# A hybrid decoder layer on eight cores: values and keys loaded by pattern, output stored from ScalarE's queue, one weight tile at a time for the first rows, denominator hops on GpSimd's queue

## What was changed

Seven things are changed.

- First rows (block 0): all eight row tiles of the first column half come first, then those of the second; the norm steps are spread to suit. The weight tiles are requested after the row tiles 2, 4 and 6 instead of two at once. VectorE prepares its small constants after the block instead of ahead of it, and TensorE waits for the constants' load alone.
- The store of values waits for each of the 16 copies and the set of ones.
- In attention ScalarE copies the accumulator after both exponentials of a step, instead of between them.
- Keys and values of the pair after next are issued by pattern: stride 16 as soon as that pattern's slots are free, then keys, then stride 4, then stride 1.
- The denominator hops are issued by GpSimd, in between the output weights.
- In the output stage ScalarE issues the stores, and SyncE only the residuals; the residual ring has 6 tiles in place of 3, the result ring 4 in place of 2.
- The reload of the normed rows for block 3 is split into eight parts, between residual tiles 8 to 22.

```diff
-    otb, po = region([("xr", 3, [128, 512], F32), ("ot", 2, [128, 512], F32)], pa)
+    otb, _ = region([("xr", 6, [128, 512], F32), ("ot", 4, [128, 512], F32)], pa)
...
     def norm_steps(bg, i, slot):
-        if i == 0:
-            count = 1 if slot < 15 else 0
-        else:
-            count = slot % 2 if i < 3 else 0
-        for _ in range(count):
+        if slot % 2 if 0 < i < 3 else i == 0 and slot % 2 == 0:
             next(bg, None)
+
+    def first_steps(bg, cb, tt):
+        if tt < 7 if cb == 0 else tt % 2:
+            next(bg, None)
+
+    def v_order(i):
+        return [(cb, tt) for cb in range(2) for tt in range(8)] if i == 0 else [(cb, tt) for tt in range(8) for cb in range(2)]
...
@@ kv_pe (kv_act, kv_dve and kv_sp follow the same order)
-        for tt in range(8):
+        for n, (cb, tt) in enumerate(v_order(i)):
             e.wait_ge(*P.done(("tr", 8 * i + tt, 0)))
             e.wait_ge(*P.done(("tr", 8 * i + tt, 1)))
-            for cb in range(2):
-                if i == 0 and tt == 0:
-                    e.wait_ge(*kv_w_in[cb].at())
-                key, b = ("v", blk, cb, tt), (2 * tt + cb) % 6
...
+            if i == 0 and tt == 0:
+                e.wait_ge(*kv_w_in[cb].at())
+            key, b = ("v", blk, cb, tt), n % 6
...
@@ attn_act
-                if h == 0 and k >= LAG and (k - LAG) % 3 == 2:
-                    hp, c, _ = step_of(k - LAG)
...
+            if k >= LAG and (k - LAG) % 3 == 2:
+                hp, c, _ = step_of(k - LAG)
...
@@ attn_sp (load_v16, load_v4 and load_v1 are the parts of the former load_v)
         for hp in range(8):
-            i = hp % 2
-            for h in range(2):
-                e.wait_ge(*P.done(("o", blk, hp, h, 1)))
-                row = 64 - h
-                e.dma_start(out=atb["den"][i][:, h, :], in_=acc_of(hp, h)[row:row + 1, :].rearrange("o (p x) -> o p x", x=8)
-                            ).then_inc(*(den_in.tick(blk, hp) if h else den_in.tick(blk, hp, 0)))
             if hp + 2 < 8:
+                for h in range(2):
+                    e.wait_ge(*pv_made.at(blk, 6 * hp + 3, h))
+                load_v16(hp + 2)
+                for h in range(2):
+                    e.wait_ge(*P.full(("s", blk, 6 * hp + 5, h)))
                 load_k(hp + 2)
-            e.wait_ge(*rden_made.at(blk, hp))
-            e.dma_start(out=d_s[2 * i:2 * i + 2].rearrange("h o (p x) -> (o p) h x", x=8),
-                        in_=atb["rden"][i][:]).then_inc(*den_out.tick(blk, hp))
+                for h in range(2):
+                    e.wait_ge(*pv_made.at(blk, 6 * hp + 4, h))
+                load_v4(hp + 2)
             if hp + 2 < 8:
-                load_v(hp + 2, 0)
-            if hp:
-                e.wait_ge(*mixb_made.at(blk, hp - 1, 1))
-            e.wait_ge(*den_out.now())
-            for h in range(2):
-                e.dma_start(out=atb["inv"][64 * h:64 * h + 64, :], in_=d_s[2 * i + h].partition_broadcast(64)
-                            ).then_inc(*(inv_in.tick(blk, hp) if h else inv_in.tick(blk, hp, 0)))
-            if hp + 2 < 8:
-                load_v(hp + 2, 1)
+                for h in range(2):
+                    e.wait_ge(*P.done(("o", blk, hp, h, 1)))
+                load_v1(hp + 2)
+
+    def attn_pool(e, blk, hp):
+        i = hp % 2
+        for h in range(2):
+            e.wait_ge(*P.done(("o", blk, hp, h, 1)))
+            row = 64 - h
+            e.dma_start(out=atb["den"][i][:, h, :], in_=acc_of(hp, h)[row:row + 1, :].rearrange("o (p x) -> o p x", x=8)
+                        ).then_inc(*(den_in.tick(blk, hp) if h else den_in.tick(blk, hp, 0)))
+        e.wait_ge(*rden_made.at(blk, hp))
+        e.dma_start(out=d_s[2 * i:2 * i + 2].rearrange("h o (p x) -> (o p) h x", x=8),
+                    in_=atb["rden"][i][:]).then_inc(*den_out.tick(blk, hp))
+        if hp:
+            e.wait_ge(*mixb_made.at(blk, hp - 1, 1))
+        e.wait_ge(*den_out.now())
+        for h in range(2):
+            e.dma_start(out=atb["inv"][64 * h:64 * h + 64, :], in_=d_s[2 * i + h].partition_broadcast(64)
+                        ).then_inc(*(inv_in.tick(blk, hp) if h else inv_in.tick(blk, hp, 0)))
...
@@ out_act: the stores of the former out_sp, issued by ScalarE after attn_act
+    def out_act(e, blk):
+        for n in range(32):
+            e.wait_ge(*P.done(("out", blk, n)))
+            for h in range(2):
...
     def out_sp(e, blk):
+        for h in range(2):
+            e.wait_ge(*P.full(("s", blk, 47, h)))
+        for n in range(32):
+            if n >= 6:
+                e.wait_ge(*P.done(("out", blk, n - 6)))
+            for h in range(2):
...
+                e.dma_start(out=otb["xr"][n % 6][64 * h:64 * h + 64, :],
+                            in_=xe[rows, n // 8 * 512:n // 8 * 512 + 512]).then_inc(*xr_in[n % 6].tick(*key))
+            if blk == 2 and n >= 8 and n % 2 == 0 and n < 24:
+                if n == 8:
+                    e.wait_ge(*P.full(("bg", 2, 7, 1)))
+                j = n - 8
+                e.dma_start(out=hTA[:, j:j + 2], in_=h_s[:, j:j + 2]).then_inc(*(h_in.tick() if n == 22 else h_in.tick(n)))
...
@@ tensor
-            e.wait_ge(*vec05_made.at())
+            e.wait_ge(*consts_in.at())
...
@@ gpsimd
             for n, kind in enumerate(("v", "v", "k", "k")):
-                if n >= 2:
-                    e.wait_ge(*x_in[0].at(3 * n - 3))
+                if n:
+                    e.wait_ge(*x_in[2 * n % 3].at(2 * n))
...
             for n, (stage, blk, kind, i) in enumerate(loads):
+                if kind == "out" and i in (1, 2):
+                    for hp in range(4 * i - 4, 3 * i + 1):
+                        attn_pool(e, blk, hp)
+                if kind == "out" and i == 3:
+                    attn_pool(e, blk, 7)
```

More of the change, by code:

```diff
@@ L294, in build_once @@
     mixb_made = sg.make("mixb_made")
-    xr_in = [sg.make(f"xr_in{i}", 16) for i in range(3)]
+    xr_in = [sg.make(f"xr_in{i}", 16) for i in range(6)]
     ot_made = sg.make("ot_made")
-    ot_out = [sg.make(f"ot_out{i}", 16) for i in range(2)]
+    ot_out = [sg.make(f"ot_out{i}", 16) for i in range(4)]
     loads = []
@@ L411, in kv_pe @@
                 next(bg)
-        for tt in range(8):
+        for n, (cb, tt) in enumerate(v_order(i)):
             e.wait_ge(*P.done(("tr", 8 * i + tt, 0)))
             e.wait_ge(*P.done(("tr", 8 * i + tt, 1)))
-            for cb in range(2):
-                if i == 0 and tt == 0:
-                    e.wait_ge(*kv_w_in[cb].at())
-                key, b = ("v", blk, cb, tt), (2 * tt + cb) % 6
[L419 to L425, removed]
+            if i == 0 and tt == 0:
+                e.wait_ge(*kv_w_in[cb].at())
+            key, b = ("v", blk, cb, tt), n % 6
+            for s in P.take(key, b):
+                e.wait_ge(*s)
+            for c in range(16):
+                m = e.matmul(bank(b), lhsT=H[:, c, tt * 128:(tt + 1) * 128], rhs=wkv[cb][:, c, :],
+                             start=(c == 0), stop=(c == 15))
+            m.then_inc(*P.filled(key))
+            if i == 0:
+                first_steps(bg, cb, tt)
+            elif cb == 1:
+                norm_steps(bg, i, tt)
         def proj(hp, half):
@@ L461, in kv_act @@
                 next(bg)
[L462 to L465, removed]
-                    e.wait_ge(*v_stored.at(ORDER[i - 1]))
[L467 to L472, removed]
+        for cb, tt in v_order(i):
+            if i == 0:
+                first_steps(bg, cb, tt)
+            elif cb == 0:
+                norm_steps(bg, i, tt)
+            if cb == 0:
+                if tt == 0 and i:
+                    e.wait_ge(*v_stored.at(ORDER[i - 1]))
+                key = ("v", blk, 0, tt)
+                e.wait_ge(*P.full(key))
+                e.copy(out=kvb["vnat"][:, tt, 0:4, :, 0:64],
+                       in_=bank(P.unit(key)).rearrange("p (g h e) -> p g h e", h=2, e=64)).then_inc(*P.freed(key))
         for hp in range(8):
@@ L494, in kv_dve @@
         if i == 0:
-            e.memset(ones_v, 1.0).then_inc(*ones_set.tick(0, 0))
-            e.wait_ge(*ones_set.now())
-            e.tensor_scalar(out=ones_v, in0=ones_v, scalar1=flag[:, 0:1], scalar2=None, op0=ALU.mult).then_inc(*ones_set.tick(0))
             for _ in range(3):
                 next(bg)
[L500 to L509, removed]
+        for cb, tt in v_order(i):
+            if i == 0:
+                first_steps(bg, cb, tt)
+            elif cb == 0:
+                norm_steps(bg, i, tt)
+            if cb == 1:
+                if tt == 0 and i:
+                    e.wait_ge(*v_stored.at(ORDER[i - 1]))
+                if tt == 0 and i in (0, 2):
+                    e.memset(ones_v, 1.0).then_inc(*(ones_set.tick(2) if i else ones_set.tick(0, 0)))
+                if tt == 0 and i == 0:
+                    e.wait_ge(*consts_in.at())
+                    e.wait_ge(*ones_set.now())
+                    e.tensor_scalar(out=ones_v, in0=ones_v, scalar1=flag[:, 0:1], scalar2=None,
```

(93 more changed lines are left out.)

## What the kernel has to compute

```python
h = rms_norm(x, norm_g)                                   # D_MODEL 2048
z = h @ w_in
a_val, a_glu, a_gate, q, k, v, b_gate = split(z)          # 1024 columns each
u = a_val * sigmoid(a_glu)
u = silu(layer_norm(causal_depthwise_conv(u, conv_w, conv_b), ...))   # width 31
y_a = (u @ conv_pw_w + conv_pw_b) * silu(a_gate)
q, k = rms_norm(q per head), rms_norm(k per head)         # 16 heads of 64
# (window, dilation) in (128,1), (512,4), (2048,16): causal band of 128 keys by stride,
# the three outputs mixed by their softmax denominators
o = dilated_attention_mixture(q, k, v)
y_b = o * silu(b_gate)
return x + concat([y_a, y_b]) @ w_out
```

## Baseline

| what | before |
|---|---|
| time, median of 3 runs | 1894.76 us (1893.62 to 1900.21) |
| profiled execution, own time | 1897.2 us |
| its span, slowest of 8 cores (core 1) | 1895.7 us |
| spans of the eight cores | 1873.3 to 1895.7 us |
| TensorE busy | 1623.1 us (86%) |
| VectorE busy | 693.9 us (37%) |
| ScalarE busy | 643.8 us (34%) |
| mean granted TensorE clock of the cores | 0.953 to 0.958 |
| TensorE's scores (L971) awaiting ScalarE's exponentials | 42.2 us in 49 waits |
| residuals (xr, from xe) in the chain that ended last | 7% of the span |
| one value tile (16 matmuls of 512 columns) in the chain | 3.45 us |
| DMA busy share, slices 24 to 26 of 40 (output of block 2) | 7, 9, 8 tenths |

### One profiled run, no edit

How to read it: one execution, slowest core, us unless ns; L and a number is a source line. 1 busy time by engine, 2 the same in 40 slices (tenths; PEclk the granted TensorE clock), 3 DMA queues, 4 the chain that set the end, 5 groups by cost and what they waited for, 6 DMA issues and landing times.

```text
span 1895.7 us, 27929 instructions; the slowest of 8 cores (1873.3 to 1895.7 us)
## 1 busy us (share of the span) xinstructions
PE 1623.1 (86%) x10912; PEld 834.2 (44%) x10912; DVE 693.9 (37%) x803; ACT 643.8 (34%) x808; POOL 39.2 (2%) x39
## 2 busy tenths in 40 slices
PE   1799999999999899859885878949999589868898
PEld 1355444444444455423553533425555234545443
DVE  1334333231023343432564631133433515546422
ACT  2347344252231111562564600001113833646200
POOL 0000000000000000000000000000000000000000
PEclk9899999999999899989998999979999899989999
DMA  9987354510671707549468579852536594676486
GB/s 203 176 195 164 73 122 124 156 52 17 113 111 24 112 24 109 95 118 177 73 129 148 106 190 204 189 116 42 95 65 106 119 171 73 138 134 138 92 202 175
DMA packets 236529, 230.84 MB, mean 122 GB/s; under 512 B 113904, under 2 KB 195824, under 8 KB 231792
## 3 DMA queue, kind: packets, MB, share of 16 engines
q1 hardware_dynamic: 166976, 157.28, 34.6%
q0 software_dynamic: 68272, 71.60, 25.5%
q10 hardware_dynamic: 1152, 0.16, 0.1%
HBM read 253.80 MB, written 46.66 MB: 159 GB/s over the span
## 4 chain that ended last, share of the span: by engine, by line
PE 52%; DMA 18%; ACT 10%; DVE 7%; issue 6%; SPq 5%; another core or an unknown queue 1%; ACTq 0%; DVEq 0%; POOLq 0%
PE PP L574 14%; PE PP L422 12%; PE PP L435 9%; DMA xr<-xe 7%; ACT pt L1038 3%; PE PP L656 3%; DMA vt<-v_s 3%; PE PP L602 3%; PE PP L990 2%; PE PP L971 2%; DMA wbuf<-w_in 2%; SPq L1217 2%; PE PP L881 2%; PE PP L1006 2%; PE PP L391 2%
## 5 line engine op out<-in xcount | busy, mean ns | idle before, releaser
L574 PE MATMUL PP<-hT,wbuf 128*128 128x512 bf16 x1536 | 342.0, 384 | 28.9 <-DVE ot L1188 21.4
L1038 ACT ACTIVATE pt<-PP 128x1024 bf16<-128x1024 f32 x192 | 189.7, 1024 | 186.6 <-PE PP L971 126.2
L1165 PE MATMUL PP<-wbuf,mixT 128*128 128x512 bf16 x1024 | 232.6, 390 | 23.1 <-DVE ot L1188 12.6
L574 PEld LDWEIGHTS PP<-hT,wbuf 128*128 128x128 bf16 x1536 | 151.5, 99 | 211.2 <-issue 39.3
L1065 DVE TENSOR_TENSOR pt<-pt,masks 128x1024 bf16<-128x1024 bf16 x192 | 131.8, 691 | 150.5 <-ACT pt L1038 148.4
L1165 PEld LDWEIGHTS PP<-wbuf,mixT 128*128 128x128 bf16 x1024 | 101.6, 100 | 153.2 <-issue 41.1
L990 PE MATMUL PP<-pt,vt 128*128 128x128 bf16 (+2 forms) x1728 | 109.2, 219 | 37.8 <-DMA vt<-v_s 31.9
L1006 PE MATMUL PP<-hT,wbuf 128*128 128x512 bf16 x512 | 133.5, 395 | 2.0 <-DVE mixT L839 2.0
L422 PE MATMUL PP<-wbuf,hTB 128*128 128x512 bf16 x512 | 116.1, 387 | 17.3 <-DMA wbuf<-w_in 17.3
L693 ACT ACTIVATE th<-PP 128x1024 f32<-128x1024 f32 x16 | 16.4, 1025 | 323.8 <-PE PP L574 323.8
L881 PE MATMUL PP<-hT,wbuf 128*128 128x512 bf16 x512 | 117.9, 385 | 9.7 <-DVE mixT L919 9.7
(11 more groups left out here) (94 smaller groups left out, 1644.8 us busy)
## 6 DMA issues: line engine op xcount, KB each, us to landing
wbuf<-w_in POOLq DMA_DIRECT2D x23, 2048.0 KB, 20.6
xt<-xe SPq DMA_DIRECT2D x64, 512.0 KB, 7.3
wbuf<-w_out POOLq DMA_DIRECT2D x8, 2048.0 KB, 18.5
xr<-xe SPq DMA_DIRECT2D x128, 128.0 KB, 3.6
out<-ot SPq DMA_DIRECT2D x128, 128.0 KB, 2.5
kTw<-kT_s SPq DMA_DIRECT2D x16, 768.0 KB, 5.6
v_s<-vnat SPq DMA_DIRECT2D x8, 1056.0 KB, 11.8
vt<-v_s SPq DMA_DIRECT2D x16, 528.0 KB, 7.2
```

The source lines that it names most:

```text
L574: m = e.matmul(pair(key)[:, half * 512:half * 512 + 512], lhsT=wb[:, ck, (c % 4) * 128:(c % 4) * 128 + 128], rhs=hTA[:, ck, half * 512:hal ...
L1038: e.activation(out=atb["pt"][(2 * k + h) % 6][:], in_=pair(key)[:], func=AF.Exp, scale=0.125).then_inc(*P.freed(key))
L1165: m = e.matmul(bank(b), lhsT=mixT[:, c, tt * 128:(tt + 1) * 128], rhs=wb[:, c, :], start=(c == 0), stop=(c == 15))
```

## A guess before measuring

TensorE, busy 1623 of 1896 us, was taken to set the time, so only its idle time could be won. Gains of 70 us, less 13, plus 3, made 60 us: 1835 us, 8 times in 10 between 1803 and 1868.

## On the chip

Faster: a run takes 1.5% less time than it did.

The changed kernel takes 1868.8 us (median of four runs, 1863.1 to 1872.8). Against the kernel before on the same chip its ratio is 0.9853, with a 95% interval of 0.9813 to 0.9894: 26 us faster by the two medians and 28 us by the ratio, where 60 us were forecast. The profiled execution has a span of 1868.8 us on its slowest core, core 5, and of 1821.8 to 1868.8 us over the eight.

The account below looks back on a forecast made before the run.

Parts of the forecast that it names:

- the output stage: Output of block 2: residuals from a ring of six on a queue without stores, adds following TensorE; 25 of 34 us won.
- the output of block 3: Last block's output stage: little to give, 97.6 us against 91.0 us needed; 3 us won.
- the charge for the hops behind a weight load: Attention: last pair's hops queue behind a 2 MB weight load, 5 us lost per block, and 3 us for pair 4.
- ScalarE's copy: Attention: ScalarE's second exponential no longer waits behind an accumulator copy; 8 of 42 us won.
- First rows: Start: second weight tile needed only after eight tiles, but norming must feed them twice as fast; 10 of 17.3 us won.
- Values: Attention: each part issued when its pattern's slots are free, ahead of the denominator hops; 27 of 31.9 us won.
- The way to slower: Attention: every pair's hops lag by a load's 18.5 us, 16 times 6 us and a doubled first phase; 1915 us, slower 0.05.

## Review

### Why the prediction was wrong

**What was right, and the main cause of the gain.** The time fell, by 1.5%, where 3.2% were forecast. The main cause is the output stage: with a ring of six residual tiles, the stores on another queue and the split reload, VectorE's adds of block 2 wait 79.5 us for transfers on the slowest core, where in the loop of store, load and add they waited 109.2 us, and the stage is 29 us shorter in the median of the cores. With that part alone put back the kernel took 1888.9 and 1894.0 us, as long as the kernel before it (1887.4 to 1911.6 us on that chip). The forecast put its worth at 25 us; putting it back moved the stage and the one behind it by 26 us. That the size came out is in part luck. The forecast had the adds follow TensorE; in fact VectorE still waits those 79.5 us for stores and residuals, and 0.8 us for TensorE, and the 26 us are what is left of 39 us after the next stage gave 13 us back. That the output of block 3 had little to give was right too (125.7 us before, 127.1 us after).

**The step that failed: the charge for the hops behind a weight load.** The hops are the three small transfers that carry a pair's denominators, and the change put them on GpSimd's queue. The forecast saw that the last pair's hops would queue behind a 2 MB weight load there and charged 5 us in each block, and 3 us for pair 4, 13 us in all. That was under-sized, by its own rows too: a load that lands after 18.5 us against a first hop of 6.24 us leaves room for 12 us in each block, and it gave no reason for 5. Measured, the first hop of the last pair took 20.03 us on the slowest core and 14.0 to 20.0 us on all cores in both blocks, that of pair 4 8.2 to 13.2 us, and that of any other pair, with no load just ahead of it, 1.8 to 6.2 us. With two weight tiles issued behind the hops instead of ahead of them, and nothing else changed, the kernel took 1841.4 us, by the ratios to the kernel before 1.2% or about 22 us less, although the output stages then waited 38.6 us for those tiles. The two attention stages were 9.9 and 7.3 us shorter. With the hops back on SyncE's queue, the load in flight all the same, the hop took 6.59 us in place of 20.03 us and the two output stages were 8.8 and 6.6 us shorter; but there the attention stages grew by 6.8 and 7.5 us, and the kernel's 1856.5 us were not clearly less. The four shorter stages of the two runs add up to an estimate of about 33 us for the charge of 13; no one run shows them together. For pair 4 it is not shown whether the order in the queue or the load's traffic held the hop.

A late hop reaches TensorE because VectorE meets it in order: it waits for the last pair's denominators before it mixes the pair before, so the output matmuls are stopped twice in a block (four waits, 25.7 us). For pair 4 the same wait holds up the accumulator copies (8.9 and 8.1 us), and so TensorE. The Trainium skill, page "DMA: Bandwidth & Descriptors", section "Queues, rings and completion order", says that a DMA engine goes round between the rings of different queues; the 6.59 us beside the load in another queue agree. That descriptors of one ring are taken in order the section says of the queues of SyncE and ScalarE; on GpSimd's queue the 20.03 us behind the load are what such an order would give.

**ScalarE's copy, 8 us forecast.** It is worth nothing that can be measured: with the copy put back between the exponentials attention took 172.4 and 171.0 us, against 172.6 and 170.0 us. The wait for exponentials was read as ScalarE's order, but moving the copy only changed the name of the wait, 57.3 us of exponentials and copies together in place of 60.7 us. That its cause is VectorE's work once per pair is likely and was not tried.

**First rows, 10 us forecast.** 4 to 5 us: with the old order put back the start was 4.1 us longer. The wait for the second weight tile did go, but the rows had to be normed twice as fast, and the DMA share of the start was already at 1.0 or above, so a wait for normed rows (10.5 us in place of 3.3 us) took most of its place.

**Values, 27 us forecast.** Right in its mechanism: the waits for value tiles (31.9 us) are gone. Attention lost 12.9 and 11.4 us, and with two weight tiles behind the hops it lost 22.8 and 18.7 us against the kernel before. The difference is the weight loads ahead of the hops again. The 41 us are more than the value tiles' waits; what the rest comes from was not taken apart.

**Traffic given back.** The output stage of block 2 lost 29 us, and the convolution stage behind it gained 13 us. The forecast had the DMA engines at nine tenths there and took 25 of 34 us for it, which was the right size for the two stages together. The bytes still cost: with 26 of 32 residual tiles left out in block 2 the kernel took 1842.4 us, by the ratios about 24 us less. Of these the trace of one execution shows 7.0 us in the convolution stage and none beyond noise in the output stage.

**The way to slower, 1915 us.** It had every pair's hops lag by a whole load. Only the pairs with a load just ahead of them lagged. Its price doesn't follow from its terms either: 16 times 6 us in place of the charge of 13 us give about 1918 us before anything is added for the first phase.

**The sum.** Taken with the sizes that the runs gave, start 5, attention 41, output of block 2 with the stage behind it 26, output of block 3 5 (125.7 to 120.5 us with the hops on SyncE's queue, where the forecast's rows left 6.6 us and it took 3) and hops -33 make 44 us, which is what the medians of these stages add up to; the other stages took about 4 us more. The median core's span fell by 34.8 us, the mean of the eight by 37.7 us and the slowest one's by 26.9 us: in these two executions the slowest core was 10.8 us above the median before and 18.7 us after. That spread belongs to the one execution: in the other three of the changed kernel it was 6.0 to 9.4 us, and the median core was 2 to 12 us longer. What made it was not tried.

### What to carry to other kernels

Before small transfers on the critical path are moved to a queue, look for the large ones that are issued on it just ahead of them: here a hop of 4 KB took 14 to 20 us behind a 2 MB load and 2 to 7 us without one ahead of it, and issuing the load after the hops won 1.2% of the kernel by itself. A wait that is put down to an engine is not its instruction order until that order has been changed in a run: here the copy's place was worth nothing, and the wait of about 60 us only changed its name. A loop of store, load and add through a ring of two or three tiles is worth breaking even where the DMA engines are nine tenths busy, but count the stage behind it too, since nearly half of the gain (13 of 29 us) was given back there. One execution's stages carry a few us of noise and its median core about ten: set them beside the times of all runs before a small difference is read.

### What the runs showed of the hardware that was not expected

- Issuing is not always short: with the hops on SyncE's queue, four value loads of 99 KB each held SyncE for 11.95 us and the two issues of the hop behind them for 7.07 us, where the same two took 1.64 us a pair later. A 2 MB load of GpSimd's queue was in flight during the slow ones and not during the quick ones; that it held them was not tried.
- The last pair's first hop of 4 KB took 3.81 us (GpSimd's queue, load behind it, block 3), 6.59 us (SyncE's queue, load in flight on GpSimd's, block 2) and 20.03 us (GpSimd's queue, load ahead of it, block 2); over all cores and both blocks 2.8 to 5.8, 5.8 to 7.1 and 14.0 to 20.0 us.
